# Spreading the conditioning with TensorE, and reordering the opening, the last norm and the scan of a hybrid transformer layer

## What was changed

Four things are done together. (1) The conditioning vectors are loaded once as one row; TensorE multiplies a row of ones by it into banks, from which ScalarE takes the silu. (2) The modulation and shift tiles are issued first, with the first tokens, first weights and constants among them; the sums of squares of the context and of the second latent half move behind the first splits and beside the first products; GpSimd begins its pieces once those sums are done. (3) The token-major weights come in four loads of two tiles instead of eight of one, are all issued ahead, and are split inside the last norm's loop, tile 0 last. (4) The list of steps is reordered: the first tm product stands ahead of the transposes gT and zo, and the tm products of tiles 4, 8 and 9 are cut in their two halves and set between other steps.

```diff
+        cond_row = put("cond_row", [1, 2, D], F32, at=kb(8))
...
+        def cond_spread(pe):
+            pe.wait_ge(cond_in, 32)
+            for c in range(2):
+                for i in range(2):
+                    last = pe.matmul(bank[:, COND_BANK[c][i], :], ones[0:1, :], cond_row[:, c, i * BANK:(i + 1) * BANK],
+                                     start=True, stop=True)
+                last.then_inc(cond_mm, 1)
+
+        def shift_tensor(pe, part):
+
+            if part[0] == 0:
+                pe.wait_ge(cond_silu, 1)
+            for k in part:
                 pe.wait_ge(shift_in[k // 2 % 2], 32 * (k // 4 + 1))
                 for i in range(2):
                     last = pe.matmul(bank[0:2, 2 + i, :], cond_col[:, k], shift_w[:, k % 4, i * BANK:(i + 1) * BANK],
                                      start=(k == 0), stop=(k == DK - 1))
                 last.then_inc(shift_mm, 1)
+
+        def shift_turn(pe):
...
-                dve.wait_ge(cond_silu, 3)
+                dve.wait_ge(cond_silu, 5)
...
-            plain_block(pe, 0, 0, beside=lambda k: n1_sum(pe, 2, k))
-            plain_block(pe, 1, 0)
+            def context_sums(k):
+                for i in range(2):
+                    if k < 4:
+                        n1_sum(pe, 1, 2 * k + i)
+
+            plain_block(pe, 0, 0, beside=context_sums)
+            plain_block(pe, 1, 0, beside=lambda k: n1_sum(pe, 2, k))
...
+            pool.wait_ge(n1_stat, 3 * DK)
...
-        TM_IN = 5
+        TM_LOADS = DK // 2
+        TM_ORDER = (1, 2, 3, 4, 5, 6, 7, 0)
...
+                if 6 <= k < DK + 5:
+                    order.append(("ts", k - 6))
+                some(1)
             assert not parts
-            order += [("kvc", 2), ("sidec", 2), ("oac", 0), ("ogc", 0), *many("ts", *range(TM_IN)), ("kvc", 1),
-                      ("sidec", 1), *many("ts", *range(TM_IN, DK))]
+            order += [("ts", DK - 1), ("kvc", 2), ("sidec", 2), ("oac", 0), ("ogc", 0), ("kvc", 1), ("sidec", 1)]
...
-            [("gT", 0), ("zo", 0), ("tm", 0), ("kT", 0), ("ld", 0), ("ld", 1), ("tm", 1), ("lv", 0), ("ld", 2), ("G", 0),
+            [("tm", 0), ("gT", 0), ("zo", 0), ("kT", 0), ("ld", 0), ("ld", 1), ("tm", 1), ("lv", 0), ("ld", 2), ("G", 0),
              ("tm", 2), ("lv", 1), ("ld", 3), ("tm", 3), ("lv", 2), ("ld", 4)] +
-            [("z", 1), ("z", 2), ("lv", 3), ("ld", 5), ("z", 3), ("R", 0), ("tm", 4)] + many("E", 1, 2, 3) +
+            [("z", 1), ("z", 2), ("lv", 3), ("ld", 5), ("tmv", 4), ("z", 3), ("R", 0), ("tmk", 4)] + many("E", 1, 2, 3) +
             [("lv", 4), ("ld", 6), ("tm", 5), ("S", 0), ("z", 4), ("z", 5), ("lv", 5), ("ld", 7), ("tm", 6), ("z", 6),
-             ("z", 7), ("lv", 6), ("R", 1), ("lv", 7), ("qd", 0), ("tm", 7)] + many("E", 4, 5, 6, 7) +
-            [("kvs", 0), ("kvs", 1), ("tm", 8), ("T", 0), ("S", 1), ("z", 8), ("z", 9), ("kvs", 2), ("qT", 0), ("R", 2),
-             ("wq", 0), ("wkv", 0), ("kvn", 0), ("tm", 9), ("rot", 0), ("K", 0), ("q", 0)] + many("E", 8, 9) +
-            many("V", 0, 1) + [("s", 0)] + many("V", 2, 3) + [("max", 0), ("exp", 0), ("S", 2)] + many("V", 4, 5) +
-            [("s", 1)] + many("V", 6, 7) + [("max", 1), ("exp", 1)] + many("V", 8, 9) + [("K", 1), ("t", 0), ("o", 0)] +
+             ("z", 7), ("lv", 6), ("R", 1), ("tm", 7), ("lv", 7), ("qd", 0)] + many("E", 4, 5, 6, 7) +
+            [("tmv", 8), ("kvs", 0), ("kvs", 1), ("tmk", 8), ("T", 0), ("S", 1), ("tmv", 9), ("z", 8), ("z", 9), ("tmk", 9),
+             ("kvs", 2), ("qT", 0), ("R", 2), ("wq", 0), ("wkv", 0), ("kvn", 0), ("rot", 0), ("q", 0)] +
+            many("E", 8, 9) + [("K", 0)] + many("V", 0, 1) + [("s", 0)] + many("V", 2, 3) +
+            [("max", 0), ("exp", 0), ("S", 2)] + many("V", 4, 5) +
+            [("s", 1)] + many("V", 6, 7) + [("max", 1), ("exp", 1), ("K", 1)] + many("V", 8, 9) + [("t", 0), ("o", 0)] +
...
-            def tm_load(k):
-                sp.dma_start(tm_raw[:, k], w_tm[k]).then_inc(tm_in[k % TM_IN][0], 16)
+            def tm_load(j):
+                sp.dma_start(tm_raw[:, 2 * j:2 * j + 2], w_tm[2 * j:2 * j + 2].rearrange("k p c -> p k c"))\
+                    .then_inc(tm_in[j][0], 16)
...
-            def tm(t):
+            def tm(t, parts=("gv", "gk")):
                 c = chunk_of(t)
                 x = slice(t * P - CHUNKS[c][0], (t + 1) * P - CHUNKS[c][0])
-                for name, cols in (("gv", slice(GATES, 3 * GATES)), ("gk", slice(0, GATES))):
+                for name in parts:
+                    cols = slice(GATES, 3 * GATES) if name == "gv" else slice(0, GATES)
                     acc = claim(pe, (name, t))[:, 0:cols.stop - cols.start]
-                    for k in range(DK):
+                    for i, k in enumerate(TM_ORDER):
                         if t == 0:
-                            pe.wait_ge(tm_lo_s, k + 1)
+                            pe.wait_ge(tm_lo_s, i + 1)
                         last = split3(pe, acc, (a_hi[c][:, k, x], a_lo[c][:, k, x]),
-                                      (tm_hi[:, k, cols], tm_lo[:, k, cols]), k == 0, k == DK - 1)
+                                      (tm_hi[:, k, cols], tm_lo[:, k, cols]), i == 0, i == DK - 1)
...
-            def ts(k):
+            def ts(i):
+                k = TM_ORDER[i]
+                if i == 0:
+                    act.wait_ge(n2.scaled, 4 * DK)
+                if k == 7:
+                    act.wait_ge(n2.scaled, 5 * DK + 3)
                 if k == 0:
-
-                    act.wait_ge(n2.scaled, N2_STEPS * DK)
-                    full(act, ("og", 0))
-                landed, loads = tm_in[k % TM_IN]
-                act.wait_ge(landed, 16 * (loads + k // TM_IN + 1))
+                    own_read(act, 3 * OW_SLOTS)
+                landed, loads = tm_in[k // 2]
+                act.wait_ge(landed, 16 * (loads + 1))
...
-            for c in range(2):
-                sp.dma_start(cond_all[c][:, :], cond[c].partition_broadcast(P)).then_inc(cond_in, 16)
-            x_load(sp, 0)
-            w1_load(sp, 0)
-            for t, src in ((bada_sb, b_ada), (pre_sb, pre), (post_sb, post), (const_sb, consts_d)):
-                sp.dma_start(t[:], src).then_inc(consts_in, 16)
+            sp.dma_start(cond_row[:, :, :], cond.rearrange("(o c) d -> o c d", o=1)).then_inc(cond_in, 16)
             for k in range(DK):
                 ada_a_load(sp, k)
                 shift_load(sp, k)
+                if k == 1:
+                    x_load(sp, 0)
+                if k == 3:
+                    w1_load(sp, 0)
+                    for t, src in ((bada_sb, b_ada), (pre_sb, pre), (post_sb, post), (const_sb, consts_d)):
+                        sp.dma_start(t[:], src).then_inc(consts_in, 16)
...
-            act.wait_ge(cond_in, 48)
+            act.wait_ge(cond_in, 32)
             act.activation(cond_col[:, :, :], cond_col[:, :, :], ACT.Silu).then_inc(cond_silu, 1)
             for c in range(2):
-                act.activation(cond_all[c][:, :], cond_all[c][:, :], ACT.Silu).then_inc(cond_silu, 1)
+                act.wait_ge(cond_mm, c + 1)
+                for i in range(2):
+                    act.activation(cond_all[c][:, i * BANK:(i + 1) * BANK], bank[:, COND_BANK[c][i], :], ACT.Silu)\
+                        .then_inc(cond_silu, 1)
...
-                n1_square(act, 1, k)
+                n1_high(act, 0, k)
+                if k < 4:
+                    for i in range(2):
+                        n1_square(act, 1, 2 * k + i)
+                if k == 5:
+                    n1_rooted(act, 1)
             for k in range(DK):
-                n1_high(act, 0, k)
+                n1_high(act, 1, k)
                 n1_square(act, 2, k)
-                if k == 2:
-                    n1_rooted(act, 1)
-            for q in (1, 2):
-                for k in range(DK):
-                    n1_high(act, q, k)
-                    if q == 1 and k == 3:
-                        n1_rooted(act, 2)
+            n1_rooted(act, 2)
+            for k in range(DK):
+                n1_high(act, 2, k)
...
+            cond_spread(pe)
+            shift_tensor(pe, range(2))
             for k in range(DK):
                 n1_sum(pe, 0, k)
-            shift_tensor(pe)
-            for k in range(DK):
-                n1_sum(pe, 1, k)
+            shift_tensor(pe, range(2, DK))
+            shift_turn(pe)
             first_tensor(pe)
```

More of the change, by code:

```diff
@@ L302, in build @@
         cond_in, cond_silu, ada_mul, gains_done = (sem(n) for n in ("cond_in", "cond_silu", "ada_mul", "gains_done"))
-        shift_mm, shift_out = sem("shift_mm"), sem("shift_out")
+        shift_mm, shift_out, cond_mm = sem("shift_mm"), sem("shift_out"), sem("cond_mm")
+        COND_BANK = ((0, 4), (6, 7))
         ADA_A = 2 * DK
@@ L328, in ada_load @@
             sp.dma_start(ada_w[:, :], w_ada[UNITS[n][0] - DK]).then_inc(ada_in, 16)
-        def shift_tensor(pe):
-            pe.wait_ge(cond_silu, 1)
-            for k in range(DK):
+        def cond_spread(pe):
```

(46 more changed lines are left out.)

## The program it belongs to

```python
def ffn_sublayer(x, g_pre, g_post, shift, scale, gate, w_in, w_out):
    h = modulate(rmsnorm(x, g_pre), shift, scale)
    a, b = jnp.split(h @ w_in, 2, axis=-1)
    y = (jax.nn.silu(a) * b) @ w_out
    return x + MACARON_WEIGHT * gate[:, None, :] * rmsnorm(y, g_post)

# one layer (c: conditioning of the 1024 latent tokens, c_ctx: of the 256 context tokens)
m_lat = jnp.split(jax.nn.silu(c) @ w_ada + b_ada, 9, axis=-1)          # w_ada: 1024 x 9216
m_ctx = jnp.split((jax.nn.silu(c_ctx) @ w_ada + b_ada)[None], 9, axis=-1)
h_lat = ffn_sublayer(x, ..., m_lat[0], m_lat[1], m_lat[2], ffn1_w_in, ffn1_w_out)
h_ctx = ffn_sublayer(ctx, ..., m_ctx[0], m_ctx[1], m_ctx[2], ffn1_w_in, ffn1_w_out)
a_lat = modulate(rmsnorm(h_lat, norm_pre[1]), m_lat[3], m_lat[4])
a_ctx = modulate(rmsnorm(h_ctx, norm_pre[1]), m_ctx[3], m_ctx[4])
# mixer: a @ w_in gives attention's queries and keys, and the linear attention's q, k, v, gates;
# attention over 1280 keys; a chunked scan in both directions; then @ w_out
y_lat, _ = token_mixing(a_lat, a_ctx, angles, p, False)
h_lat = h_lat + m_lat[5] * rmsnorm(y_lat, norm_post[1])
return ffn_sublayer(h_lat, ..., m_lat[6], m_lat[7], m_lat[8], ffn2_w_in, ffn2_w_out)
```

## The kernel as it stood

| what | before |
|---|---|
| time, median of 3 runs (lowest to highest) | 1431.22 us (1387.01 to 1528.27) |
| the profiled execution's own time / span of its slowest core | 1392.12 / 1390.2 us |
| spans of the 8 cores | 1373.6 to 1390.2 us |
| TensorE matmuls, busy | 1273.5 us (92%) |
| VectorE / ScalarE / GpSimd, busy | 957.9 / 567.6 / 258.3 us |
| moved by DMA, mean | 243.98 MB, 175 GB/s |
| the conditioning, spread by DMA | 2 copies of 512 KB at the start |
| modulation and shift weights at the start | 8 + 8 tiles of 512 KB |
| GpSimd's pieces of w2: number, first and last store | 44, at 13.4 and 581.0 us |
| one piece's transfers | 2 loads of 128 KB, a store of 256 KB |
| first load of a summed w2 piece | 695.0 us |
| split of one token-major tile | ScalarE 0.84 us, VectorE about 0.9 us |

### One profiled run, no edit

One profiled execution on the slowest core, in us unless ns is written; L12 is line 12 of the kernel. 1 busy time (PEld: TensorE's weight loads), 2 busy tenths in 40 slices (PEclk: granted clock), 3 DMA queues, 4 the chain that ended last, 5 costly groups with the idle time before them and its releaser, 6 DMA issues. The chain is left out here.

```text
span 1390.2 us, 17421 instructions; the slowest of 8 cores (1373.6 to 1390.2 us)
## 1 busy us (share of the span) xinstructions
PE 1273.5 (92%) x6432; PEld 1054.3 (76%) x6432; DVE 957.9 (69%) x1397; ACT 567.6 (41%) x867; POOL 258.3 (19%) x360
## 2 busy tenths in 40 slices
PE   3797999999999999999999999999699888886996
PEld 1276788878888888888888887987587767785885
DVE  1798888778888788796565668877513335546884
ACT  3274222222222222323554544646512345546673
POOL 3344434334333443300000100000111001000000
PEclk9899999999999999999999999999899999876998
DMA  9833666666676676655897755863300000327791
GB/s 272 244 107 113 204 213 198 208 215 199 208 229 199 207 242 191 205 183 179 265 296 233 229 177 164 256 181 123 125 1 1 16 1 1 121 91 272 260 344 46
DMA packets 93716, 243.98 MB, mean 175 GB/s; under 512 B 11456, under 2 KB 25152, under 8 KB 90688
## 3 DMA queue, kind: packets, MB, share of 16 engines
q1 hardware_dynamic: 85888, 219.79, 49.6%
q0 software_dynamic: 7744, 23.08, 5.3%
HBM read 204.81 MB, written 38.01 MB: 175 GB/s over the span
## 5 line engine op out<-in xcount | busy, mean ns | idle before, releaser
L61 PE MATMUL bank<-b_hi,s_hi 128*128 128x512 f32 x620 | 245.8, 396 | 9.7 <-DVE s_lo L715 9.1
L62 PE MATMUL bank<-b_lo,s_hi 128*128 128x512 f32 x620 | 243.0, 392 | 0.0
L63 PE MATMUL bank<-b_hi,s_lo 128*128 128x512 f32 x620 | 242.2, 391 | 0.0
L61 PEld LDWEIGHTS bank<-b_hi,s_hi 128*128 128x128 f32 x620 | 117.4, 189 | 37.8 <-DVE s_lo L715 10.4
L63 PEld LDWEIGHTS bank<-b_hi,s_lo 128*128 128x128 f32 x620 | 117.1, 189 | 24.8
L62 PEld LDWEIGHTS bank<-b_lo,s_hi 128*128 128x128 f32 x620 | 117.4, 189 | 23.5 <-issue 1.1
L61 PE MATMUL bank<-yu_hi,yw_hi 128*128 128x512 f32 x308 | 120.6, 392 | 3.5 <-DVE yu_lo L1237 2.0
L356 DVE CUSTOM_DVE_ANT_0 ada_w<-ada_w,cond_context 128x1024 f32<-128x1024 f32 x80 | 98.3, 1229 | 33.8 <-DMA ada_w<-in_w_ada 33.5
L62 PE MATMUL bank<-yu_lo,yw_hi 128*128 128x512 f32 x308 | 119.9, 389 | 0.0
L63 PE MATMUL bank<-yu_hi,yw_lo 128*128 128x512 f32 x308 | 119.9, 389 | 0.0
L61 PE MATMUL bank<-bc_hi,s_hi 128*128 128x256 f32 x352 | 101.6, 289 | 11.7 <-DVE v L977 11.2
(11 more groups left out here) (358 smaller groups left out, 2946.3 us busy)
## 6 DMA issues: line engine op xcount, KB each, us to landing
ada_w<-in_w_ada SPq DMA_DIRECT2D x80, 512.0 KB, 4.3
w_raw<-in_f_in SPq DMA_DIRECT2D x44, 512.0 KB, 6.2
g_raw<-in_f_in SPq DMA_DIRECT2D x11, 2048.0 KB, 13.5
yu_raw<-u_op SPq DMA_DIRECT2D x77, 256.0 KB, 4.0
w2s<-in_f_out POOLq DMA_DIRECT2D x88, 128.0 KB, 3.5
w_s<-w2s POOLq DMA_DIRECT2D x44, 256.0 KB, 4.5
u_op<-v SPq DMA_DIRECT2D x44, 256.0 KB, 4.6
yw_raw<-w_s SPq DMA_DIRECT2D x44, 256.0 KB, 3.1
```

Source lines behind the costliest of these rows:

```text
L61: pe.matmul(acc, w[0], x[0], start=start, stop=False)
L62: pe.matmul(acc, w[0], x[1], start=False, stop=False)
L63: return pe.matmul(acc, w[1], x[0], start=False, stop=stop)
```

## On the chip

New time over old: 0.9901, so faster.

The changed kernel takes 0.9901 of the time before, 95% interval 0.9884 to 0.9918: 1376.45 against 1392.52 us (medians of 5 runs), or about 13.8 us less of 1390. The profiled execution took 1376.45 us.

A forecast was written before the change was run, and what follows sets the result against it. TensorE runs nearly without a break, so only what starts it sooner counts. Opening 9, last norm 7 and scan 4 us sum to 20 us off the 1390 us span: 1370 us, range 1355 to 1386.

The forecast's parts named there:

- opening: Up to the first products: transfers set the pace; dropping two broadcasts and holding back GpSimd's weight sums takes 9 us off.
- last norm: From 992 to 1005 us: splitting token-major weights in the loop saves about 10 us, 16 more instructions give some back: 7 off.
- scan: Products put ahead of waits of 3.7 us on attn and 2.0 us on kv_sq; with smaller waits behind, 4 us off.
- The other side: Slower case, 1396 us: last norm's loop longer by 7 us, new bank waits in the scan, later GpSimd sums slowing TensorE.

## Looking back

### Why the prediction was right, and where it missed

The forecast was 1370 us, within 2%, from three terms: 9 us in the opening, 7 in the last norm, 4 in the scan. The kernel took 1376.45, inside the range of 1355 to 1386. The direction was right, and so was the judgement that the gain would stay under 2%. Two of the three terms were too large and one too small: with about 1, 12 and 0 us measured for them, the 5 us that the last norm gave beyond its forecast hid part of the 12 that the other two fell short. That the sum of 20 us came as near to the measured 14 as it did is partly luck.

**Main cause of the outcome.** The kernel is about 14 us (1.0%) faster because TensorE no longer stands idle between the last norm and the first token-major product. The kernel before with the last norm's part and the new steps took 0.9903 of the time, the whole change 0.9901. With the last norm's part alone, a core's way from the mixer's first key product to a product near the end fell from 425.6 to 413.3 us. Before, TensorE worked 2.7 us in the 13 us from 992 to 1005 at a granted clock of 0.65, while ScalarE and VectorE split the token-major weights; now they are split earlier, in the loop of the last norm, and TensorE is busy 12.15 of 13 us at 1.00. In the kernel's time the change brings 13.8 us, on the median core 11.4.

**Last norm: right mechanism, term mis-sized (7 forecast, 12 measured).** The forecast took 10 us of idle time and gave 3 back for 16 more splits in two in-order queues. It took the queues of ScalarE and VectorE as nearly full. The time from the first key product to the last own product grew by only 1.7 us in the two profiled slowest cores (940.5 to 990.9 before, 937.8 to 989.85 after), since ScalarE stood waiting for the own-token loads anyway (12.5 us in six waits before, from 960 to 992 us; 8.9 us in six waits now) and the splits went into those waits. The forecast also left out the clock. After the gap the products ran at 1.2 GHz until 1009.4 us: the first token-major tile took 10.7 us (1004.96 to 1015.68), against 8.5 us now, all of it at 2.4 GHz (991.34 to 999.8). The Trainium skill, page "TensorE: Matmul & The Clock Gate", section "Wait — 56ns, not 53.3ns?", gives 426.7 ns from start to start of 512 columns on the cold array and 215.7 on the warm one. The traces have 430 and 227 to 230 ns for these products, so the cold figure agrees, and the warm time is a little longer here.

**Opening: the step that failed (9 forecast, about 1 measured).** The forecast said that the transfers set the pace up to the first product, and took every microsecond won there as won for good. The first half was even too modest: the first product came 12.5 us sooner on the median core. Holding GpSimd's pieces back gave 5.1 us of it (forecast at 4 us, from 1.25 MB at 297 GB/s): without the hold the kernel took 0.9942 in place of 0.9901. The second half failed: at the first product on the context tokens only 3.1 us were left. The sums of squares that made way for the first product did not disappear. With them put back where they were, and all else as changed, that context product came at 73.0 instead of 80.7 us and the kernel took 0.9853 of the time, 6.7 us less than with the whole change. The later sums are thus the part of the change that cost time. The traces show two ways. TensorE waits for the first split anyway, and the context's sums used to fill that time: without them it stands idle 2.8 us there and does the sums afterwards. And the eight sums of the second latent half now end with the second tile's block, so the root came late; VectorE waited 8.8 us for it, the last low part of the context stood behind that wait in VectorE's queue, and TensorE waited 2.6 us for the low part. Until then TensorE had work, so most of the 8.8 us did not count. The kernel before with the opening's changes alone took 0.999.

**Scan: removed waits do not add up (4 forecast, 0 measured).** The waits of 3.7 us (on VectorE's `attn`) and 2.0 us (on ScalarE's `kv_sq`) went, as forecast, and the first scores of the attention came 4 us nearer to the first token-major product. But the token-major product of tile 9 had stood between the query weights' split and the query product, and moving it brought a wait of 5.5 us for the query weights' low part. A second new wait, 3.2 us on `later`, stands early in the scan; the 4 us are what is left at the first scores after both. Behind the scores a third new wait, 3.6 us for the value parts, and two old ones, on ScalarE's `probs` and `rows`, that grew by 1.1 and 1.3 us took the rest. With the old steps put back the changed kernel took 0.9895 of the time, against 0.9901. Which wait took how much is read from the traces, not shown by a run of its own.

**The other side.** The forecast named three ways to a slower kernel. The longer loop of the last norm cost 1.7 us, not 7. The new waits in the reordered scan came and took that term away. GpSimd's pieces ended near 637 us (631 estimated), with their first use past 690, and TensorE's waits from 600 to 860 us are those of before within 0.3 us.

**Left open.** 3 us of head start at the context product are about 0 at the mixer's first key product. The first feed-forward part between them takes 540 to 551 us from core to core in one and the same profile, with TensorE's waits for VectorE's sums of 4.0 us on one core and 11.1 on another, so a loss of this size can't be told from that spread, and it wasn't isolated. One pattern points to GpSimd's held-back pieces: from the context product to the mixer's first key product the median core takes 848.3 to 850.9 us in the four kernels that do not hold them back, and 851.5 to 856.8 in the four that do (in two of these read on cores 0 to 3). But the kernels that hold them back also start sooner, and the two that differ in the hold alone are only 1.1 us apart (850.4 without it, 851.5 with it).

### What to carry to other kernels

When work is moved from ahead of the first product to beside a later one, follow it to its own reader, and look at what it used to fill: here eight sums of squares became the last thing before a root on which VectorE's queue, and with it the next product, waited, and others no longer filled a wait that TensorE had anyway. A row at the start of the busy stretch shows only half; read a second one 30 us on. And filling the waits of a loop in which an engine stands waiting for loads can cost much less than the busy time put in (here 1.7 us for eight splits on each of two engines), while a wait removed in a chain of three engines is worth only what no other wait takes up.

### What the runs showed of the hardware

- Spreading two rows of 1024 over 128 partitions took TensorE 7.2 us (eight instructions of 1.06 us median), at a time when it had nothing else to do. The broadcasts that it replaces took 1 MB of transfers, in an opening whose DMA engines were 0.99 busy before the first products.
- GpSimd's 1.31 MB cost 5.1 us at the first product, or 257 GB/s, in a stretch (12 to 50 us) in which the eight cores move 301 to 314 GB/s each.
- With the context's sums in TensorE's wait for the first split the granted clock was 1.00 from 50 to 55 us on all eight cores; with TensorE idle for 2.8 us there it was 0.59 to 0.89, and 0.70 on the slowest core.
- Before, TensorE's granted clock fell to 0.59 and 0.50 from 995 to 1005 us, around the end of a wait of 7.9 us (991.9 to 999.7), and was 0.55 in the next 5 us, although the products had begun; with the gap filled it stayed at 1.00 from 985 to 1010 us.
